# First layer's tiles on GpSimd's queue with norms ahead, and one tile's layer-norm statistics spread by TensorE

**Profile.** How to read it: one execution, slowest core, us unless ns; L and a number is a source line. 1 busy time by engine, 2 the same in 40 slices (tenths; PEclk the granted TensorE clock), 3 DMA queues, 4 the chain that set the end, 5 groups by cost and what they waited for, 6 DMA issues and landing times.

```text
span 2153.8 us, 56789 instructions; the slowest of 8 cores (2135.5 to 2153.8 us)
## 1 busy us (share of the span) xinstructions
PE 1792.1 (83%) x20272; PEld 1043.2 (48%) x20424; DVE 1007.1 (47%) x1995; ACT 1028.1 (48%) x2366; POOL 456.6 (21%) x712
## 2 busy tenths in 40 slices
PE   1124999378889999999999989975989999999996
PEld 1012555245546655566564535532545555555543
DVE  0112111077546756667683531106744666666735
ACT  1123333146565665556673433323655666666632
POOL 2000111143122223222230011014212222222300
PEclk9956999789989999999999999987989999999898
DMA  9414877751143123330231158663022222221213
GB/s 181 125 16 64 173 159 161 115 101 29 25 86 63 27 52 68 62 63 21 45 68 40 21 104 174 140 110 64 21 37 56 47 47 47 47 46 32 56 37 127
DMA packets 113518, 159.18 MB, mean 74 GB/s; under 512 B 24156, under 2 KB 87644, under 8 KB 111196
## 3 DMA queue, kind: packets, MB, share of 16 engines
q0 software_dynamic: 27168, 75.02, 21.2%
q1 hardware_dynamic: 86076, 80.51, 15.1%
HBM read 201.74 MB, written 22.99 MB: 104 GB/s over the span
## 4 chain that ended last, share of the span: by engine, by line
PE 72%; DMA 10%; ACT 6%; issue 5%; DVE 3%; SPq 2%; POOL 2%; ACTq 0%; DVEq 0%; POOLq 0%
PE PS L682 22%; PE PS L757 8%; PE PS L836 7%; PE PS L855 5%; PE PS L792 5%; PE PS L729 5%; PE PS L772 4%; PE PS L816 4%; DMA TR<-rs 3%; PE PS L827 3%; PE PS L864 3%; PE PS L825 2%; DMA ms<-MST 2%; DMA U<-us 2%; SPq L1299 2%
## 5 line engine op out<-in xcount | busy, mean ns | idle before, releaser
L1133 DVE TENSOR_REDUCE ST<-PS 128x1 f32<-128x896 f32 (+2 forms) x424 | 368.5, 869 | 327.2 <-PE PS L827 251.0
L1284 POOL TENSOR_TENSOR ST<-ST,POWS 128x1 f32<-128x1 f32 x424 | 230.7, 544 | 706.5 <-ACT P L1003 702.6
L1003 ACT ACTIVATE P<-PS,ST 128x896 bf16<-128x896 f32 (+2 forms) x424 | 351.7, 829 | 13.0 <-DVE ST L1133 11.0
L682 PE MATMUL PS<-HS,CAB 128*128 128x512 bf16 (+2 forms) x867 | 166.6, 347 | 91.8 <-ACT HS L898 87.7
L992 ACT ACTIVATE OS<-PS,ST 128x64 bf16<-128x64 f32 x424 | 133.5, 315 | 197.2 <-PE PS L855 167.1
L1142 DVE COPY PT<-PS 128x896 bf16<-128x896 bf16 (+2 forms) x424 | 214.6, 506 | 26.1 <-PE PS L855 23.0
L836 PE MATMUL PS<-IDB,P 128*128 128x128 bf16 x2264 | 204.0, 224 | 1.5 <-ACT P L1003 1.2
L836 PEld LDWEIGHTS PS<-IDB,P 128*128 128x128 bf16 x2264 | 128.5, 98 | 123.1 <-issue 111.6
L682 PEld LDWEIGHTS PS<-HS,CAB 128*128 128x128 bf16 x896 | 85.9, 100 | 166.6 <-issue 107.2
L898 ACT ACTIVATE HS<-T,MODS 128x256 bf16<-128x256 f32 (+5 forms) x176 | 80.7, 505 | 146.2 <-DVE T L1052 145.5
L1052 DVE SCALAR_TENSOR_TENSOR T<-X,AMOD,TR 128x512 f32<-128x512 f32 (+3 forms) x144 | 96.3, 701 | 115.1 <-DMA TR<-rs 115.1
(11 more groups left out here) (119 smaller groups left out, 2944.1 us busy)
## 6 DMA issues: line engine op xcount, KB each, us to landing
ADAW<-ada_w POOLq DMA_DIRECT2D x40, 512.0 KB, 6.7
U<-us SPq DMA_DIRECT2D x128, 135.0 KB, 4.7
NWP<-nwp POOLq DMA_DIRECT2D x16, 768.0 KB, 10.5
U<-up SPq DMA_DIRECT2D x64, 138.8 KB, 4.4
CAB<-cab POOLq DMA_DIRECT2D x16, 512.0 KB, 8.1
TM<-tm POOLq DMA_DIRECT2D x16, 480.0 KB, 7.4
U<-us SPq DMA_DIRECT2D x64, 75.0 KB, 4.8
ADA<-ada_w POOLq DMA_DIRECT2D x8, 512.0 KB, 21.1
```

What stands on the lines that cost most here:

```text
L682: ins = pe.matmul(bank(b, nt), lhsT=wt[:, c, col:col + 128], rhs=hid(ti, c, nt), start=(c == 0), stop=(c == NCH - 1))
L1003: act.activation(out=PB[k % 3][:, 0:nk], in_=PS[k % 2][:, lo:lo + nk], func=AF.Exp, bias=ST[k % 8][:, 1:2], scale=1.0, accum_out=ST[k % 8] ...
L1133: dve.tensor_reduce(out=ST[k % 8][:, 1:2], in_=PS[k % 2][:, lo:lo + key_count(unit)], axis=AX.X, op=ALU.max, negate=True).then_inc(*mark(" ...
L1284: pool.tensor_tensor(out=ST[k % 8][:, 3:4], in0=ST[k % 8][:, 2:3], in1=POWS[:, 0:1], op=ALU.pow).then_inc(*mark("inv", l, n, u))
```

**Starting point.**

| what | value |
|---|---|
| median of the timed runs | 2155.33 us |
| the profiled execution | 2154.84 us, span of its slowest core 2153.8 us |
| span of all cores | 2135.5 to 2153.8 us |
| granted TensorE clock, mean of a core | 0.917 to 0.923 |
| TensorE busy | 1792.1 us (83%) |
| ScalarE, VectorE, GpSimd busy | 1028.1, 1007.1, 456.6 us |
| chain that ended last, by kind | PE 72%, DMA 10%, ACT 6%, issue 5% |
| ScalarE square (L891), mean of one | 564 ns |
| ScalarE norm output (L898), mean of one | 505 ns |

**Computes.**

```python
def rms_norm(x, g):
    y = x * lax.rsqrt(jnp.mean(x * x, axis=-1, keepdims=True) + EPS)
    return y * g

def modulate(x, g, shift, scale):
    return rms_norm(x, g) * (1 + scale[:, None]) + shift[:, None]

def conv_branch(h, w_in, dw_w, dw_b, ln_g, ln_b, w_out):   # D = 1024
    a, b, z = jnp.split(h @ w_in, 3, axis=-1)
    u = a * jax.nn.sigmoid(b)
    u = depthwise_conv31(u, dw_w) + dw_b
    u = layer_norm(u, ln_g, ln_b)
    u = jax.nn.silu(u) * jax.nn.silu(z)
    return u @ w_out

# each layer: x = x + gate * mixer(modulate(x, g, shift, scale))
# (shift, scale, gate) = split(silu(c) @ ada_w + ada_b)
```

**Change tried.** In the first layer tile 0 of `x` stays on SyncE's queue; tiles 1, 2 and 3 are issued by GpSimd between the first and the second `cab` load, tile 4 after the second, and the host lays out each tile so that a partition's share is contiguous. The squares and rstd of tile 1 come ahead of the norm of tile 0, those of tiles 2 and 3 behind the first `ab`, those of tile 4 behind the second. In both conv layers the layer-norm statistics of the first gate tile no longer go through memory: TensorE multiplies them, broadcast over columns, with an identity into two banks (`spread`), and VectorE copies these to `LNB` (`lnfill`). The other tiles' go through memory as before. The loads of the second half of `wz`, of `wo` and of `nwp` are issued later, and `wz` also waits for the last `U4` load.

```diff
@@ -165,8 +165,6 @@
                         due.append((k + 2, ("u4", l, n, ti - 1)))
                     if ti == slast:
                         due.append((k + 2, ("u4", l, n, ti)))
-                if k == len(seq) - 1:
-                    add(("wz", l, 1))
             else:
                 while due:
                     add(due.pop(0)[1])
@@ -179,9 +177,7 @@
                     add(("taps", l, n + 2))
             if k >= 4 and k % 4 == 0:
                 ada_step()
-        add(("wo", l, 0))
-        add(("wo", l, 1))
-        add(("nwp", l + 1, 0))
+        add(("wz", l, 1))
         ada_until(l)
 
     def stat(l, ti, c):
@@ -200,14 +196,19 @@
         if conv:
             for ti in tl:
                 add(("lnstat", l, ti))
-            add(("lnread", l, tl[0]))
             add(("lnread", l, tl[1]))
+            add(("lnfill", l, tl[0]))
+            add(("wo", l, 0))
+            add(("wo", l, 1))
+            add(("nwp", l + 1, 0))
         left, gates = [], []
         for i, ti in enumerate(tl + [None]):
             late = 3 if ti is not None else 0
             for s in range(NCH + late):
                 if ti is not None and s < NCH:
                     add(("z", l, ti, s))
+                    if conv and i == 0 and s == 0:
+                        add(("spread", l, ti))
                     gates.append(("gate", l, ti, s))
                     if i < 2 and conv and s % 2 == 1:
                         ada_step()
@@ -321,20 +322,27 @@
 
     for b in range(8):
         add(("adaload", 0, b))
-    for n in range(2):
-        add(("cab", 0, n))
+    add(("cab", 0, 0))
+    for ti in (1, 2, 3):
+        add(("xload", 0, ti))
+    add(("cab", 0, 1))
+    add(("xload", 0, 4))
     ada_load()
     ada_load()
     add(("upad", 0))
     tl = tiles(0)
-    for c in range(NCH):
-        order.extend(stat(0, 0, c))
+
+    def stats(*which):
+        return [it for ti in which for c in range(NCH) for it in stat(0, ti, c)]
+
+    order.extend(stats(0))
     for b in range(8):
         add(("ada", 0, b))
         add(("adasum", 0, b))
     add(("amod", 0))
     before = {k: mods(0, ti) for k, ti in enumerate(tl)}
-    behind = {k: [it for c in range(NCH) for it in stat(0, ti, c)] for k, ti in enumerate(tl[1:])}
+    before[0] = stats(1) + before[0]
+    behind = {0: stats(2, 3), 1: stats(4)}
     for l in range(DEPTH):
         if l % 2 == 0:
             conv_a(l, before, behind)
@@ -377,6 +385,8 @@
             plan[it] = [take(6, "ln_var", l, tiles(l + 1)[-1])] if it[2:] == (0, tiles(l)[0]) else [(6, None)]
         elif what == "z":
             plan[it] = [turn((0, 1, 2), "zgate", *key)]
+        elif what == "spread":
+            plan[it] = [take(b, "lnb_fill", *key) for b in (3, 4)]
         elif what == "out":
             plan[it] = [turn((3, 4, 5), "x", *key)]
         elif what in ("q", "k", "v"):
@@ -454,8 +464,8 @@
     def dout(name, shape):
         return nc.dram_tensor(name, list(shape), F32, kind="ExternalOutput").ap()
 
-    xsT_d = din("xsT", [D, SPAN[0]])
-    xpT_d = din("xpT", [D, TP])
+    xt_d = {ti: din("x%d" % ti, [128, NCH, width(0, ti)]) for ti in range(4)}
+    xt_d[4] = din("xp", [128, NCH, TP])
     cvec_d = din("cvec", [128, NCH, 2])
     pv_d = din("pv", [128, 11, NCH])
     adab_d = din("adab", [128, 4, 24])
@@ -502,6 +512,7 @@
         g_at = place["at"]
         GT = {ti: sb("G%d" % ti, [128, NCH, min(TEND[ti], SPAN[1]) - T0[ti]], BF16) for ti in (0, 1, 2, 4)}
         IDB = sb("IDB", [128, 128], BF16)
+        IDF = sb("IDF", [128, 128], F32)
         HALF = sb("HALF", [128, 32], BF16)
         ONES = sb("ONES", [128, 1], BF16)
         POWS = sb("POWS", [128, 8], F32)
@@ -742,6 +753,17 @@
                                             start=(n == 0 and x == 0 and y == 0 and j == 0),
                                             stop=(n == NCH - 1 and ti == 4 and y == 1 and j == 3), skip_group_check=True)
                     ins.then_inc(*mark("lsum", l, n, ti))
+                elif what == "spread":
+                    _, l, ti = it
+                    q, x = width(l + 1, ti) // 4, tiles(l + 1).index(ti)
+                    w.wait_ge(*need("idf"))
+                    w.wait_ge(*need("mst", l, ti))
+                    for y in range(2):
+                        b = open_bank(it, y)
+                        for j in range(4):
+                            ins = pe.matmul(bank(b)[:, j:4 * q:4], lhsT=MST[0:q, x, y, j:j + 1].to_broadcast([q, 128]), rhs=IDF[0:q, 0:q],
+                                            start=(j == 0), stop=(j == 3), skip_group_check=True)
+                    ins.then_inc(*mark("spread_ps", l, ti))
                 elif what == "z":
                     _, l, ti, n = it
                     w.wait_ge(*need("wz_in%d" % (n // 4), l))
@@ -1086,6 +1108,13 @@
                     w.wait_ge(*need("mean_sq", l, ti))
                     dve.scalar_tensor_tensor(out=CMP[0:q, x, :], in0=bank(6)[0:q, y + 4:y + 8], scalar=EPS, in1=CMP[0:q, x, :], op0=ALU.add,
                                              op1=ALU.subtract).then_inc(*mark("ln_var", l, ti))
+                elif what == "lnfill":
+                    _, l, ti = it
+                    nt = width(l + 1, ti)
+                    w.wait_ge(*need("spread_ps", l, ti))
+                    for y in range(2):
+                        ins = dve.tensor_copy(out=LNB[0][:, y * nt:y * nt + nt], in_=bank(plan[("spread", l, ti)][y][0], nt))
+                    ins.then_inc(*mark("lnb_fill", l, ti))
                 elif what == "z" and l % 2 == 0:
                     _, l, ti, n = it
                     nt = width(l + 1, ti)
@@ -1172,6 +1201,9 @@
                         if k >= 2:
                             w.wait_ge(*need("ada_ps", (k + 6) // 12, (k + 6) % 12))
                         pool.dma_start(out=ADAW[k % 2][:], in_=ada_w_d[l, blk]).then_inc(*mark("ada_in%d" % (k % 2), l, blk, by=16))
+                elif what == "xload":
+                    ti = it[2]
+                    pool.dma_start(out=XT[ti][:, :, 0:width(0, ti)], in_=xt_d[ti]).then_inc(*mark("x_in%d" % ti, by=16))
                 elif what == "cab":
                     _, l, n = it
                     if n >= 2:
@@ -1208,6 +1240,7 @@
                             w.wait_ge(*need("z_ps", l - 1, tiles(l)[-1], NCH - 1))
                     elif l % 2 == 0:
                         w.wait_ge(*need("ab_ps", l, NCH - 1, 4))
+                        w.wait_ge(*need("u4_in%d" % ((NCH * len(tiles(l)) - 1) % NU4), l, NCH - 1, 4))
                     elif blk == 0:
                         w.wait_ge(*need("o_ps", l, NCH - 2, len(UNITS[l]) - 1))
                     else:
@@ -1228,7 +1261,10 @@
                     nt = width(l + 1, ti)
                     x = tiles(l + 1).index(ti) % 2
                     t, emptied = temps[it][0]
-                    w.wait_ge(*need("lnb_in%d" % x, l, ti))
+                    if ti == tiles(l + 1)[0]:
+                        w.wait_ge(*need("lnb_fill", l, ti))
+                    else:
+                        w.wait_ge(*need("lnb_in%d" % x, l, ti))
                     if emptied:
                         w.wait_ge(*need(*emptied))
                     pool.tensor_tensor(out=TT[t][:, :nt], in0=GT[ti][:, n, 0:nt], in1=LNB[x][:, 0:nt], op=ALU.subtract).then_inc(*mark("centred", l, ti, n))
@@ -1291,12 +1327,8 @@
             sp.dma_start(out=PV[:], in_=pv_d).then_inc(*mark("aux", by=16))
             sp.dma_start(out=ADAB[:], in_=adab_d).then_inc(*mark("aux", by=16))
             sp.dma_start(out=TAPS[:], in_=taps_d[:, 0]).then_inc(*mark("aux", by=16))
-            for ti in tiles(0):
-                nt = width(0, ti)
-                if ti == 1:
-                    w.wait_ge(*need("ada0_in5"))
-                src = xpT_d if ti == 4 else xsT_d[:, T0[ti]:T0[ti] + nt]
-                sp.dma_start(out=XT[ti][:, :, 0:nt], in_=src.rearrange("(c p) t -> p c t", p=128)).then_inc(*mark("x_in%d" % ti, by=16))
+            sp.dma_start(out=XT[0][:], in_=xt_d[0]).then_inc(*mark("x_in0", by=16))
+            sp.dma_start(out=IDF[:], in_=ident_d).then_inc(*mark("idf", by=16))
             for it in order:
                 what, l = it[0], it[1]
                 if what == "tapsin":
@@ -1317,6 +1349,8 @@
                     _, l, ti = it
                     q = width(l + 1, ti) // 4
                     x = tiles(l + 1).index(ti)
+                    if x == 0:
+                        continue
                     w.wait_ge(*need("mst", l, ti))
                     sp.dma_start(out=ms_d[l // 2, ti, 0:8 * q].rearrange("(y p j) -> p y j", y=2, j=4), in_=MST[0:q, x, :, :]).then_inc(
                         *mark("ms_out", l, ti, by=16))
@@ -1448,6 +1482,11 @@
     return np.ascontiguousarray(w.reshape(m, NCH, 128, cols // n, n).transpose(0, 3, 2, 1, 4))
 
 
+def _tile(x):
+
+    return np.ascontiguousarray(x.T.reshape(NCH, 128, x.shape[0]).transpose(1, 0, 2))
+
+
 def make_in_maps(inp):
```

(5 more changed lines are left out.)

**Outcome.** Run time went down by 3.5%.

The changed kernel takes 2090.32 us (median of 4 runs, 2086.09 to 2231.47) where the kernel before takes 2157.57. The ratio is 0.965, 95% interval 0.9582 to 0.9718, and the two medians differ by 67 us. In some executions, one of these four among them, the cores of one die or of both show a lower granted clock and take longer, and those are left out of the ratios, of the medians and ranges given for the experiments and of what these are compared with (2088.75 us for the changed kernel, 2086.09 to 2091.9). The forecast was 2040 us, between 2020 and 2070: the direction is right, the time lies 20 us above the range.

What follows compares the result with a forecast made beforehand. DMA was taken to bound the kernel at the start, then a serial loop of round trips. 2155 - 78 (first round) - 39 (both gate phases) + 2 (tile 1's statistics) = 2040 us, between 2020 and 2070.

Steps and rivals of the forecast that it cites:

- The first projection starts near 64 instead of 92 us: Kernel start: 13 MB land in an estimated 52 us, then squares of tile 1 (about 5) and norm of tile 0 (7).
- The later tiles find their rstd ready, and the round ends at 122: First projection round: only norm, projection and squares remain per later tile, ending at 122 instead of 202, about 78 us gained.
- The first gate phase saves 21 us, less 2: First conv layer: matmuls and copies (about 4 us) replace the statistics' 21.6 + 4.2 us through memory; gain 21, less perhaps 2.
- Tile 1's statistics cost perhaps 2 us: Gate phase: tile 1's statistics still go through DMA while the later-issued weights load, perhaps 2 us off the gain.
- The second gate phase saves 18 us: Second conv layer: about 4 us of matmuls and copies replace 17.7 us and a similar read through memory; gain 18.
- TensorE's other work is unchanged: Rest of the kernel: TensorE's other work stays as it was, with no term in the sum.
- tile 1 landing after 150 us and a time of 2170: Kernel start: tile 1 arrives late behind 9 MB on GpSimd's queue, delayed gate weights hold TensorE: 2170 us; slower 0.02.

**Why the forecast had the direction right and the time wrong.**

The main cause of the gain is the start of the kernel: by the end of the first projection round the median core is 65 us ahead, and at its last matmul 72 (67 in the time of the whole kernel). With the start alone, the statistics and the gate weights as before, the kernel took 2117.6 us, 46 less than the kernel before on the same chip. Of the rest of the change, the second conv layer's gate phase (from the last sum of the convolution to the first output projection) keeps its gain, while most of the first's is lost to loads: without the eight loads of modulation weights ("ada blocks") of that phase its stretch falls from 54.1 to 43.0 us, and the kernel takes 2068.7 us, 20 less than the changed one.

**The first projection starts near 64 instead of 92 us: right.** It started at 66.5. The estimate rested on bytes and the rate of the trace before, 13 MB at 250 GB/s; tile 1 landed at 54.2 us against an estimated 52. The profile after shows tile 0 usable before 18 us (TensorE sums its first squares at 17.65), which had no effect, since the norm waits for tile 1.

**The later tiles find their rstd ready, and the round ends at 122: missed by 15 us.** It ended at 136.6 (median of the cores). From 201.8 to 122 is 80 us, of which the sum carried 78, so 13 of the 15 us count in the total. The estimate let two small transfers hide behind the squares of tiles 2 and 3. Tile 1's rstd was written in 12.5 us and read back in 15.6, because the second cab block, tile 4, two ada blocks and gate weights were in flight; with those held back they took 4.4 and 4.7. That alone moved the second projection by 4.5 us. The rest, some 10 us, is read from the trace and was not tested: hand-overs that the sum had at zero, with the first projection 2.4 us later than put, the tanh of a projection ahead of the next squares, VectorE's first product ahead of ScalarE's first norm output, and an interval of 12.6 us for norm and projection of tile 1 where the sum had 11.

**The first gate phase saves 21 us, less 2: the largest miss.** It saved 1.5 (55.6 to 54.1 us). The time from the last sum of the convolution to the first subtraction did go from 32 us to 8, but that wait had hidden a burst of weights. From 330.9 to 368.3 us GpSimd's queue carried an ada block, half of the gate weights, all output weights, the first attention weights and one more ada block, 1 + 2 + 4 + 1.5 + 1 = 9.5 MB in 37.4 us, or 254 GB/s, the same rate as at the start (a MB is 1024 KB of f32 here; with one more ada block, issued at 346.8 us and landed at 371.3, it is 10.5 MB in 40.4 us, 260 GB/s). TensorE, which runs in order, met the last of the first five loads 14.0 us early. The forecast had this rate in its first line and did not apply it here. Leaving out the ada loads shortened the stretch by 11.1 us, to 43.0, so they hold most of the loss. Two runs speak for the bytes and against their order: with the output weights issued behind two more ada loads the stretch was 56.8 us, and with the gate weights issued early again it was 50.7 with a convolution 5.9 us longer. What kept the stretch at 43.0 without the ada loads was the second wait, tile 1's statistics, for which GpSimd then stood 12.9 to 17.8 us. No run took both waits away, so what is left of the forecast 21 us after that stays open.

**Tile 1's statistics cost perhaps 2 us: right for the time, by luck, and wrong for the transfer.** On the slowest core they were on their way from 334.9 to 372.7 us, not 22 us. Spreading that tile by TensorE as well shortened the stretch by only 1.8, because the ada block is awaited in the same time. The delayed gate weights made the trip slow: with the gate weights issued early again, and so landed before the statistics were written, tile 1's read was issued 5 to 8 us after the first write on all cores, instead of 19 to 38. The forecast had named the later-issued weights and put 2 us on them.

**The second gate phase saves 18 us: right.** It saved 17.6 (45.8 to 28.2). With the start alone this stretch was 47.2 us, so the gain belongs to the spread and the order of the weights. No ada blocks are left to load there, and the gate weights have landed before the statistics are written.

**TensorE's other work is unchanged: right for the work, wrong for the waits around it.** The convolutions ahead of the gate phases became 5.1 and 4.5 us shorter, since the gate weights no longer compete with the last loads of `u`: with those weights issued early again they were 198.1 and 167.9 us, against 192.2 and 163.7. Against that, the output projections of the first conv layer and both ends of the first attention layer became 2.9, 6.0 and 5.5 us longer. In the changed kernel's trace a read of rstd there took 11.45 us where that of the same core before took 6.54. Without the ada loads the two attention stretches were back at 55.5 and 117.3 us, but with two tiles spread they also were at 58.1 and 117.9, so this part is not settled. With the gate weights issued early again the end of the attention layer was at 117.1 too, and the kernel took 2074.2 us, 14.6 less than the changed one: to delay these weights gained 4 to 6 us in each convolution and may not have paid on the whole, though the intervals of the two ratios overlap and the kernels ran on two chips. The wider spread of the cores took the last 5 us or so: the median core gained 72, the slowest 66.

In sum, of 115 us forecast, the start gave 65 instead of 78, the first gate phase 1.5 instead of 19, the second 17.6 instead of 18; 9.6 came unforeseen in the convolutions, and some 21 went in the later stages (2.9 + 6.0 + 5.5, 1.4 in the next projection round, 5 after it). That makes 72 for the median core. Why those later stages became longer is open.

What the forecast feared, tile 1 landing after 150 us and a time of 2170, did not come near: it landed at 54.

**What to carry to other kernels.**

When a wait is removed, add up what else is in flight during it, at the byte rate the trace shows: a phase can be bound by its loads without a single row that says so, because another wait hides them. An in-order engine then stops at the first of those loads it meets, even where the block it waits for is not needed until later. A short trip of a few numbers through memory is priced by the traffic around it, not by its size, so its cost under load must be read from a loaded stretch, and big loads that can land before it should be issued early enough to do so.

**What the runs showed of the hardware.**

Packets of 16 bytes wait behind big ones. The DMA view of the changed kernel, 334 to 373 us, by queue (packets, MB, share of 16 engines):

```profile
q0 software_dynamic: 1016, 5.54, 100.1%
q1 hardware_dynamic: 824, 0.01, 2.3%
```

and of the kernel before, 404 to 430 us:

```profile
q0 software_dynamic: 532, 3.23, 86.7%
q1 hardware_dynamic: 1096, 0.02, 3.5%
```

The 824 small packets beside the weights, nearly all of them the statistics', took 0.018 us each in the trace's packet records, 2.3% of the engines' time, and yet tile 1's were 37 us under way, among 904 large packets of 0.69 us. With the gate weights landed before the writes, tile 1's read could be issued 5 to 8 us after the first write. The same kind of write in an idle stretch, a tile's rstd in the kernel before at 104.3 us, landed in 1.4. The Trainium skill ("DMA: Bandwidth & Descriptors", Queues, rings and completion order) says that each DMA engine takes turns between queues at the granularity of a packet. The traces agree in kind: 51 small packets per engine (824 over 16) with a large one of 0.69 us between each two give an estimated 36 us. They don't fix the ratio: before, twice as many small as large packets passed in 26 us, and on three cores of the changed kernel the trip took 19 to 20 us.

The GB/s line of the profile counts what is written, after the cast to bf16. In the stretch from 334 to 373 us it counts 5.54 MB on GpSimd's queue, 142 GB/s, while the f32 read from memory is twice that, an estimated 284 GB/s (254 to 260 above, where a MB is 1024 KB and blocks only partly moved are left out). The Trainium skill ("DMA: Bandwidth & Descriptors", Specifications) has about 358 GB/s of memory bandwidth for one core. The burst measured here, with eight cores loading, is below it.
